# Hybrid two-block layer stack on one core: slots of the split weight ring moved from multiples of 512 bytes to eight different multiples of 64 bytes

### What is the reference?

```python
# first block, per layer (DEPTH = 2)
proj = h @ w_in                       # 2048 x 5648
...                                   # sliding window attention, spatial gating, gated linear attention
out = y @ w_out                       # 2048 x 2048
return x + gate[:, None, :] * rms_norm(out, g_post)

# second block, per layer (DEPTH = 2)
h = jnp.einsum('bsd,dc->bsc', x, w_in)
...                                   # dilated mixture, forgetting attention
up_a = jnp.einsum('bsw,wd->bsd', out_a * jax.nn.silu(za), w_up_a)
up_b = jnp.einsum('bsw,wd->bsd', out_b * jax.nn.silu(zb), w_up_b)
y = jnp.einsum('bsd,de->bse', g_a * up_a + g_b * up_b, w_out)
return layer_norm(DEEPNORM_ALPHA * x + y, ln_g, ln_b)
```

### What was edited?

A slot of `whi` and of `wlo` grows by 16 unused fp32 numbers, from 4096 to 4160 bytes. `whi` begins at a multiple of 512 bytes, so its four slots now begin at 0, 64, 128 and 192 bytes past one; `wlo` follows 16640 bytes later, so its slots begin at 256, 320, 384 and 448 bytes past one. The k-tile inside a slot stays 2048 bytes from the other. All tensors behind `wlo` move by 512 bytes. ScalarE and VectorE write only the first 1024 numbers of a slot, and the matmuls' own expressions are the same as before.

```diff
--- before.py
+++ after.py
@@ -32,6 +32,7 @@
 GK = 2
 SLOTS = 4
 LINE = 128
+SHIFT = 16
 NEG = -1.0e30
 DEPTH = 2
 
@@ -315,7 +316,7 @@
             def hi(n, l=l):
                 act.wait_ge(s_w[n % SLOTS], at(l, 16 * GRAN2 // SLOTS, 16 * (n // SLOTS + 1)))
                 act.wait_ge(s_used, at(l, GRAN2, n + 1))
-                act.activation(whi[:, n % SLOTS, :], raw[:, n % SLOTS, :], ACT.Copy).then_inc(s_hi, 1)
+                act.activation(whi[:, n % SLOTS, 0:GK * CW], raw[:, n % SLOTS, :], ACT.Copy).then_inc(s_hi, 1)
 
             def fill_hi(name, l=l):
                 h, _, bank = split_views(name)
@@ -432,7 +433,7 @@
 
             def lo(n, l=l):
                 dve.wait_ge(s_hi, at(l, GRAN2, n + 1))
-                dve.tensor_tensor(wlo[:, n % SLOTS, :], raw[:, n % SLOTS, :], whi[:, n % SLOTS, :].bitcast(F32),
+                dve.tensor_tensor(wlo[:, n % SLOTS, 0:GK * CW], raw[:, n % SLOTS, :], whi[:, n % SLOTS, 0:GK * CW].bitcast(F32),
                                   ALU.subtract).then_inc(s_lo, 1)
 
             def fill_lo(name, l=l):
@@ -1411,7 +1412,7 @@
             act.wait_ge(*landed(("w", n)))
             if n >= SLOTS:
                 act.wait_ge(s_used, n - SLOTS + 1)
-            act.activation(whi[:, n % SLOTS, :], slot(("w", n)), ACT.Copy).then_inc(s_hi, 1)
+            act.activation(whi[:, n % SLOTS, 0:GK * CW], slot(("w", n)), ACT.Copy).then_inc(s_hi, 1)
 
         def fill_copy(name, dst, rows=P, n=CW):
             act.wait_ge(*filled(name))
@@ -1636,7 +1637,7 @@
 
         def lo(n):
             dve.wait_ge(s_hi, n + 1)
-            dve.tensor_tensor(wlo[:, n % SLOTS, :], slot(("w", n)), whi[:, n % SLOTS, :].bitcast(F32),
+            dve.tensor_tensor(wlo[:, n % SLOTS, 0:GK * CW], slot(("w", n)), whi[:, n % SLOTS, 0:GK * CW].bitcast(F32),
                               ALU.subtract).then_inc(s_lo, 1)
 
         def fill_lo(name):
@@ -2274,8 +2275,8 @@
         sb("border", [P, LINE // 4 * 3])
         x = sb("x", [P, TB, D])
         ident = sb("ident", [P, P])
-        rings = (sb("raw", [P, SLOTS, GK * CW]), sb("whi", [P, SLOTS, GK * CW], F32R),
-                 sb("wlo", [P, SLOTS, GK * CW], F32R))
+        rings = (sb("raw", [P, SLOTS, GK * CW]), sb("whi", [P, SLOTS, GK * CW + SHIFT], F32R),
+                 sb("wlo", [P, SLOTS, GK * CW + SHIFT], F32R))
         acc = [ctx.enter_context(nc.psum_tensor(f"acc{i}", [P, TB, CW], F32)) for i in range(2)]
         psT = ctx.enter_context(nc.psum_tensor("psT", [P, TB, CW], F32))
         psS = ctx.enter_context(nc.psum_tensor("psS", [P, TB, CW], F32))
```

### What did one profiled run look like?

How to read it: one execution, slowest core, us unless ns; L and a number is a source line. 1 busy time by engine, 2 the same in 40 slices (tenths; PEclk the granted TensorE clock), 3 DMA queues, 4 the chain that set the end, 5 groups by cost and what they waited for, 6 DMA issues and landing times.

```text
span 2885.3 us, 35735 instructions
## 1 busy us (share of the span) xinstructions
PE 2799.2 (97%) x13346; PEld 2318.4 (80%) x13346; DVE 1792.4 (62%) x2195; ACT 1375.3 (48%) x1785; POOL 36.0 (1%) x69
## 2 busy tenths in 40 slices
PE   6799998999998999999999999999999999999998
PEld 5678786888887888888888888878888888888886
DVE  6979898768755555555445556575565545445565
ACT  4355545555544444443545544345445445545443
POOL 0000000000000000000000000000000000000000
PEclk8999999999999999999999999999999999999999
DMA  9987697865554555465554455644555655555564
GB/s 382 354 286 254 208 357 299 314 230 183 201 200 154 173 177 178 160 224 195 177 181 169 173 198 192 222 164 169 176 173 171 224 192 172 179 176 174 197 215 146
DMA packets 159991, 603.73 MB, mean 209 GB/s; under 512 B 18376, under 2 KB 18576, under 8 KB 154464
## 3 DMA queue, kind: packets, MB, share of 16 engines
q1 hardware_dynamic: 155376, 583.08, 57.7%
q0 software_dynamic: 4464, 18.55, 2.1%
HBM read 599.41 MB, written 2.14 MB: 208 GB/s over the span
## 4 chain that ended last, share of the span: by engine, by line
PE 68%; DVE 1%; DMA 0%; ACT 0%; issue 0%; SPq 0%; ACTq 0%; DVEq 0%
PE acc L781 63%; PE psT L729 2%; PE psS L762 1%; PE psS L752 1%; PE psT L735 1%; PE psS L769 0%; DMA raw<-in_w 0%; DVE wlo L435 0%; ACT whi L318 0%; DVE x L488 0%; PE psT L725 0%; DVE x L487 0%; DVE x L469 0%; DVE x L471 0%; DVE stats L454 0%
## 5 line engine op out<-in xcount | busy, mean ns | idle before, releaser
L435 DVE TENSOR_TENSOR wlo<-raw,whi 128x1024 fp32r<-128x1024 f32 x672 | 822.6, 1225 | 866.1 <-ACT whi L318 863.9
L318 ACT ACTIVATE whi<-raw 128x1024 fp32r<-128x1024 f32 x672 | 711.2, 1059 | 995.8 <-PE acc L781 981.7
L781 PE MATMUL acc<-whi,xhi 128*128 128x512 f32 x2304 | 637.8, 398 | 2.5 <-DVE xlo L441 1.5
L781 PE MATMUL acc<-whi,xlo 128*128 128x512 f32 x2304 | 619.4, 390 | 0.0
L781 PE MATMUL acc<-wlo,xhi 128*128 128x512 f32 x2304 | 619.3, 390 | 0.0
L781 PEld LDWEIGHTS acc<-whi,xlo 128*128 128x128 f32 x2304 | 433.1, 188 | 92.4
L781 PEld LDWEIGHTS acc<-wlo,xhi 128*128 128x128 f32 x2304 | 433.1, 188 | 91.5
L781 PEld LDWEIGHTS acc<-whi,xhi 128*128 128x128 f32 x2304 | 422.9, 188 | 83.5 <-DVE xlo L441 3.5
L1414 ACT ACTIVATE whi<-raw 128x1024 fp32r<-128x1024 f32 x177 | 186.9, 1058 | 269.0 <-PE acc L2173 177.7
L2173 PE MATMUL acc<-whi,hhi 128*128 128x512 f32 x864 | 249.5, 411 | 31.3 <-DVE hlo L1650 31.3
L1639 DVE TENSOR_TENSOR wlo<-raw,whi 128x1024 fp32r<-128x1024 f32 x177 | 215.2, 1223 | 90.0 <-ACT whi L1414 89.3
(11 more groups left out here) (321 smaller groups left out, 2136.0 us busy)
## 6 DMA issues: line engine op xcount, KB each, us to landing
raw<-in_w SPq DMA_DIRECT2D x849, 512.0 KB, 3.4
raw<-in_w_late SPq DMA_DIRECT2D x79, 512.0 KB, 5.1
mraw<-in_w SPq DMA_DIRECT2D x63, 512.0 KB, 4.8
mraw<-in_w_late SPq DMA_DIRECT2D x49, 512.0 KB, 4.6
b_y<-in_w_early SPq DMA_DIRECT2D x12, 1024.0 KB, 8.4
mraw<-in_w_early SPq DMA_DIRECT2D x7, 1024.0 KB, 8.8
scr<-in_w_early SPq DMA_DIRECT2D x7, 1024.0 KB, 8.8
sgl<-in_w_early SPq DMA_DIRECT2D x6, 1024.0 KB, 9.2
```

Source lines behind the costliest of these rows:

```text
L318: act.activation(whi[:, n % SLOTS, :], raw[:, n % SLOTS, :], ACT.Copy).then_inc(s_hi, 1)
L435: dve.tensor_tensor(wlo[:, n % SLOTS, :], raw[:, n % SLOTS, :], whi[:, n % SLOTS, :].bitcast(F32), ALU.subtract).then_inc(s_lo, 1)
L781: m = pe.matmul(acc[c % 2][:, tb, :], a[:, kk, tb * P:(tb + 1) * P], b[:, n % SLOTS, k * CW:(k + 1) * CW], start=(kk == 0 and q == 0), sto ...
```

### What were the times without the change?

| what | us |
|---|---|
| median of the timed executions | 2888.41 |
| lowest and highest of them | 2887.61 to 2889.22 |
| span of the profiled execution | 2885.3 |
| TensorE matmul busy (share of the span) | 2799.2 (97%) |
| TensorE weight load busy, beside the matmuls | 2318.4 (80%) |
| VectorE busy | 1792.4 (62%) |
| ScalarE busy | 1375.3 (48%) |

### What happened to the run time?

The kernel now needs 1.3% more time.

The changed kernel took 2926.81 us (2926.66 to 2926.96) against 2888.41 us: the ratio is 1.0134, with a 95% interval of 1.0118 to 1.0151. It is 38.4 us slower. That lies inside the predicted range (2868 to 2930 us), 37.8 us above the predicted 2889 us.

What follows compares the result with a forecast made beforehand. The prediction took TensorE to bound the kernel where the change acts, with ScalarE and VectorE fed late. Its sum was 2888.4 + 0 us, given as 2889 us, with 2868 to 2930 us as the range.

Steps and rivals of the forecast that it cites:

- the one mechanism named for a slower kernel: Ring matmuls: rows of 2048 bytes beginning off a multiple of 512 cost an extra read, 65 us; slower by over 2%: 0.13.
- The change removes and adds no instruction, and TensorE bounds the kernel: Whole kernel: same instructions, only addresses move; TensorE is busy 1969.12 of 1985.00 us from 900 us to the end.
- The term for the matmuls is 0: Ring matmuls of 512 columns: they keep their pace of 226.7 ns, as groups of four start evenly; 0 us.
- A gain would need a conflict of phases that hits every matmul alike: Ring matmuls: a gain needs part of the 226.7 ns to be such a conflict; faster by over 2%: 0.04.
- Idle time of ScalarE and VectorE would swallow a longer copy or subtraction: ScalarE's copy (1059 ns) and VectorE's subtraction (1225 ns): growth by some per cent would vanish in the idle time before them.
- A row that begins off a multiple of 512 bytes costs an extra read, 7.1 ns for five matmuls in six, 65 us: Ring matmuls: extra read worth 64 bytes, 9,100 times 7.1 ns, giving 2953 us; slower by over 2%: 0.13.

### Why the prediction missed the slowdown

The predicted time was 2889 us, with a range up to 2930 us and a chance of 0.83 for a difference under 2%. The measured 2926.81 us, ratio 1.0134, lies inside both. That was luck as far as the slowdown goes: the sum forecast no change, and neither the sum nor the one mechanism named for a slower kernel (2953 us) gives 2927 us.

**The main cause.** The change set the moving rows of three slots in four off the phase of the stationary tiles, and TensorE's pace goes by that distance. The moving rows are the rows of 512 weights in `whi` and `wlo` (the ring, four slots each) that a matmul streams; the stationary tile is the 128x128 tile of the other operand that it loads first. Let the distance be the start of the moving row minus the start of the stationary tile, modulo 256 bytes. Seven layouts of the same kernel, with slots of 4096 bytes and without another difference in the work, gave:

| moving rows at, bytes past a multiple of 512 | stationary tiles at | distance | ratio to the kernel before | ns from start to start |
|---|---|---|---|---|
| 256 | 0 | 0 | 0.9994 | 227.5 |
| 192 | 192 | 0 | 1.0006 | 227.5 |
| 64 | 0 | 64 | 1.0067 | 229.2 |
| 0 | 192 | 64 | 1.0064 | 229.2 |
| 128 | 0 | 128 | 1.0171 | 232.4 |
| 192 | 0 | 192 | 1.0201 | 233.3 |
| 0 | 64 | 192 | 1.0201 | 233.4 |

Neither address decides alone: with the moving rows at 192 the kernel takes 2947.58 us beside stationary tiles at 0, and 2889.20 us beside stationary tiles at 192. The change gives a quarter of the granules (a slot's worth of weights, twelve matmuls) each of the distances 0, 64, 128 and 192. The mean of the four ratios (0.9994, 1.0067, 1.0171, 1.0201) is 1.0108, and the change measured 1.0134 (1.0118 to 1.0151). So the distance explains some four fifths of the loss.

**"The change removes and adds no instruction, and TensorE bounds the kernel": right.** 35735 instructions in both, and TensorE's share of the span is 97% in both. As TensorE is rarely short of work (2.5 us of idle time before the 2304 matmuls of the largest group), each ns of pace goes nearly straight into the end: 3.8 ns times 10944 matmuls is 41.6 us, and the profiled span grew by 39.6 us.

**"The term for the matmuls is 0": wrong, and this is the step that failed.** It measured 3.8 ns for each matmul, and the kernel took 38.4 us more. The reason given for it was that the groups of four matmuls start evenly in the trace of the kernel before. That was read rightly, 226.7 ns each, but it can only tell that nothing disturbs the pace at the distances which the kernel has. All its moving rows and stationary tiles lay at multiples of 512 bytes, a distance of 0 for each of these matmuls. No row of that trace shows another distance for these matmuls, so evenness at the one point was no measure of the others. It was a reason for no gain, and was used as one for no loss.

**"A gain would need a conflict of phases that hits every matmul alike", held for unlikely: no gain showed.** None of the seven layouts had a pace under the 227.5 ns of the kernel before.

**"Idle time of ScalarE and VectorE would swallow a longer copy or subtraction": not put to use.** Copy and subtraction stayed at 1059 and 1225 ns; their idle time grew, since TensorE gives slots back later.

**"A row that begins off a multiple of 512 bytes costs an extra read, 7.1 ns for five matmuls in six, 65 us": the right side for the wrong reason.** With all moving rows 256 bytes past a multiple of 512 the kernel took 2887.78 us against 2889.23. And where the cost exists it has three sizes, 1.7, 4.9 and 5.8 ns (229.2, 232.4 and 233.3 less 227.5), not one.

**What stays open.** About a fifth of the loss: 231.3 ns was measured as mean pace, and the mean of the four layouts with the ring alone at 256, 64, 128 or 192 bytes is 230.6; 0.7 ns times 10944 is 7.7 us. In the trace most of it lies in the first four matmuls of a granule, where ScalarE mostly writes the neighbouring slot, which in the changed kernel has another phase than the slot being read: in the granules of slots 0 and 1 these four take 3.4 ns more in the mean than in the layouts with that one phase throughout, and the other eight 0.2 ns more; in slots 2 and 3 the first four show no such rise in the mean (0.9 ns more and 0.9 ns less). The writes can't be the whole reason. The first matmul of a granule in slot 1, before ScalarE's write and with VectorE idle too, took 236.6 ns (82 of them, second block), against 230.3 ns (83) where all slots lie at 64 bytes. In slot 0 the traces do speak for the writes: the fourth matmul took 232.6 ns where ScalarE's write lay beside it (114) and 230.8 ns where it did not (40), against 226.7 and 231.9 ns in the kernel before. No run took this apart.

The mechanism behind the distance is open too, as no run took the weight loads away. That the two reads of TensorE meet in SBUF fits what the runs show: the load of the next stationary tile lies beside the stream of the matmul before it, and the distance between the two addresses counts. The load itself did not get longer. Its rows (lengths in ns: lowest, median, highest) in the kernel before and in the one with the ring alone at 192 bytes:
```profile
L781 PEld LDWEIGHTS acc<-wlo,xhi x2304: 187/188/330, 897.3 to 2872.1; 128*128 128x128 f32 x192
L781 PEld LDWEIGHTS acc<-wlo,xhi x2304: 187/187/330, 911.3 to 2933.7; 128*128 128x128 f32 x192
```
The matmul's own median length went from 389 to 394 ns. So a meeting of the two reads is the likely mechanism and not a shown one, and why 64 bytes cost less than 192 stays open.

The Trainium skill says, in "TensorE: Matmul & The Clock Gate", section "Step-by-step: what each phase is for", that TensorE reads SBUF through two independent ports, one for the moving operand and one for the weight load. In "SBUF — State Buffer", section "SBUF: two separate sides", it says that TensorE's port never waits on anyone. The traces here agree that weight load and matmul run side by side (2318.4 us of loads beside 2799.2 us of matmuls in a span of 2885.3). They speak against taking from this that addresses do not matter: with the distance between the two operands alone changed, the pace went from 227.5 to 233.3 ns, and the measurement decides.

### What carries over to other kernels?

Where a kernel streams long fp32r matmuls with a weight load beside each, give the moving rows and the stationary tiles the same start modulo 256 bytes; here each wrong distance cost between 0.6% and 2.0% of the whole kernel, and a right one at 192 bytes was as good as one at 0. Keeping every address at a multiple of 64 bytes does not make padding that staggers the slots of a ring free. Before adding it, or a small tensor ahead of others, look at what it does to both operands of the matmul that bounds the kernel. And an even pace in a trace speaks only of the layouts which that trace contains.

### What did the runs show of the hardware that was not expected?

- The pace of a 128x128 by 512 fp32r matmul depends on the distance between its two operands' starts modulo 256 bytes, by 0, 1.7, 4.9 and 5.8 ns on 227.5 for 0, 64, 128 and 192 bytes. It has a sign: 64 and 192 are not alike. The distance of 128 was measured in one layout only, the others in two or more.
- A common offset of both operands by 192 bytes is free (2889.20 us against 2887.30, ratio 1.0006), and so is a start of the moving rows at 256 bytes past a multiple of 512 (2887.78 against 2889.23, ratio 0.9994).
- ScalarE's copy (1059 or 1060 ns) and VectorE's subtraction (1225 ns) with fp32r output didn't react to 64, 128, 192 or 256 bytes of offset between input and output.
